# The copy of the second turning of retention queries, placed ahead of T4's low part on VectorE

### Which function is being tuned?

```python
h = rms_norm(x, g_pre)
proj = jnp.einsum('bsd,dc->bsc', h, w_in)
rq, rk, rv, rg, aq, ak, av, ag = jnp.split(proj, bounds, axis=-1)
# retention: chunks of 128 rows, 4 heads, a state of keys times values carried over chunks
scores = jnp.einsum('bnihd,bnjhd->bnhij', qc, kc) * intra_decay
kv = jnp.einsum('bnjhd,hj,bnjhe->bnhde', kc, zeta, vc)
...
att = swa_sink_attention(aq, ak, av, sinks)   # window of 128, with sinks
mixed = jnp.concatenate([ret * silu(rg), att * silu(ag)], axis=-1)
x = x + rms_norm(mixed @ w_out, g_post)
```

### What does the change do?

VectorE's list of work before the first pair is put in another order; nothing else is changed. The copy `keep_turned(3)`, the low part of P2's left side, the two small steps `row_var` and the sum s4 now stand ahead of T4's low part.

```diff
             make_s2(0)
             scale_a(0, 1)
             left_low("P6", 0)
+            keep_turned(3)
+            left_low("P2", 0)
+            row_var(4)
+            make_s4(0)
+            row_var(5)
             t4_low()
-            row_var(4)
-            left_low("P2", 0)
-            make_s4(0)
-            keep_turned(3)
-            row_var(5)
             left_low("P7", 0)
             pair_scales(1)
             for s in range(PAIRS):
```

### What did one profiled run look like?

One profiled execution on the slowest core, in us unless ns is written; L12 is line 12 of the kernel. 1 busy time (PEld: TensorE's weight loads), 2 busy tenths in 40 slices (PEclk: granted clock), 3 DMA queues, 4 the chain that ended last, 5 costly groups with the idle time before them and its releaser, 6 DMA issues.

```text
span 287.5 us, 4941 instructions; the slowest of 8 cores (286.8 to 287.5 us)
## 1 busy us (share of the span) xinstructions
PE 276.8 (96%) x1401; PEld 231.9 (81%) x1401; DVE 193.8 (67%) x414; ACT 158.7 (55%) x350; POOL 17.6 (6%) x25
## 2 busy tenths in 40 slices
PE   7999999999998999999999999999999999999991
PEld 7788888888886788887888887988888888789880
DVE  2767467999797566577659559576845945629453
ACT  3758796799483655655575277177337614422030
POOL 0000100004202010010001001001000000001100
PEclk9999999999999999999999999999999999999998
DMA  6999999942406324234213323320105034523502
GB/s 158 311 315 321 345 306 327 329 167 73 147 3 214 78 93 128 76 104 115 52 52 107 87 73 109 112 73 25 53 0 146 2 121 115 190 89 115 107 34 113
DMA packets 15065, 38.69 MB, mean 135 GB/s; under 512 B 1856, under 2 KB 1984, under 8 KB 15040
## 3 DMA queue, kind: packets, MB, share of 16 engines
q1 hardware_dynamic: 14896, 38.39, 44.1%
q10 hardware_dynamic: 144, 0.00, 0.0%
HBM read 37.34 MB, written 1.05 MB: 134 GB/s over the span
## 4 chain that ended last, share of the span: by engine, by line
PE 86%; DMA 4%; SPq 3%; DVE 2%; issue 2%; ACT 1%; DVEq 0%; POOLq 0%; ACTq 0%
PE proj L738 45%; PE proj L632 19%; PE proj L836 8%; PE ps_state L681 4%; DMA kv_sb<-x_turned 4%; SPq L463 3%; PE proj L779 3%; PE ps_pair L753 1%; PE ps_state L647 1%; PE ps_turn L675 1%; PE ps_pair L813 1%; PE ps_pair L816 1%; PE ps_turn L791 1%; PE ps_turn L766 1%; PE proj L703 0%
## 5 line engine op out<-in xcount | busy, mean ns | idle before, releaser
L738 PE MATMUL proj<-w_sb,x_sb 128*128 128x512 f32 x588 | 139.8, 394 | 0.3 <-ACT tok L1075 0.3
L738 PEld LDWEIGHTS proj<-w_sb,x_sb 128*128 128x128 f32 x588 | 108.6, 188 | 22.8 <-issue 0.8
L632 PE MATMUL proj<-w_sb,x_sb 128*128 128x512 f32 x240 | 55.5, 391 | 0.0
L632 PEld LDWEIGHTS proj<-w_sb,x_sb 128*128 128x128 f32 x240 | 44.8, 188 | 9.2
L1051 ACT CAST x_sb<-stage 128x512 fp32r<-128x512 f32 x35 | 21.1, 623 | 45.2 <-DVE stage L1345 45.2
L1375 DVE TENSOR_TENSOR x_sb<-stage,x_sb 128x512 fp32r<-128x512 f32 x35 | 23.6, 685 | 17.7 <-ACT x_sb L1051 17.7
L604 POOL TENSOR_TENSOR rs<-zs,minus_half 128x1 f32<-128x1 f32 x16 | 14.2, 897 | 186.0 <-DVE zs L1305 186.0
L1345 DVE SCALAR_TENSOR_TENSOR stage<-stage,gain,proj 128x128 f32<-128x128 f32 x48 | 13.4, 341 | 13.1 <-PE proj L703 13.1
L1025 ACT ACTIVATE stage<-stage,gain 128x128 f32<-128x128 f32 x56 | 17.8, 393 | 2.0 <-DMA stage<-x_turned 2.0
L926 ACT ACTIVATE stage<-stage 128x1024 f32<-128x1024 f32 x16 | 17.0, 1066 | 1.7 <-DMA stage<-x_rows 1.6
L1375 DVE TENSOR_TENSOR x_sb<-s_sb,x_sb 128x512 fp32r<-128x512 f32 x14 | 9.7, 691 | 7.4 <-ACT x_sb L1051 6.7
(11 more groups left out here) (164 smaller groups left out, 359.2 us busy)
## 6 DMA issues: line engine op xcount, KB each, us to landing
stage<-x_rows SPq DMA_DIRECT2D x18, 512.0 KB, 3.5
stage<-x_turned SPq DMA_DIRECT2D x28, 256.0 KB, 2.7
late<-first SPq DMA_DIRECT2D x8, 256.0 KB, 6.2
stage<-w_blocks SPq DMA_DIRECT2D x4, 512.0 KB, 9.3
late<-w_lates SPq DMA_DIRECT2D x4, 512.0 KB, 11.5
stage<-w_out_att SPq DMA_DIRECT2D x4, 512.0 KB, 4.3
stage<-w_out_ret SPq DMA_DIRECT2D x4, 512.0 KB, 3.6
stage<-first SPq DMA_DIRECT2D x6, 256.0 KB, 8.2
```

Of the source, the lines that this page charges most:

```text
L632: mm = nc.tensor.matmul(own_bank(b, t)[:, :], x_part(t, xp, k), w_part(b, wp, k), start=(k == 0 and xp + wp == 0), stop=(k == KT - 1 and x ...
L738: mm = nc.tensor.matmul(bank[:, :], left(g, xp)[:, k, :], w_sb[:, RIGHT_SLOT[p], wp, k, :], start=(p in ("P1", "P5", "P2") and k == 0 and ...
```

### How fast was the old version?

| what | value |
|---|---|
| time, median of 3 runs | 289.03 us (289.0 to 289.62) |
| the profiled execution: time, span of its slowest core | 289.29 us, 287.5 us |
| TensorE busy | 276.8 us, 96% |
| VectorE busy | 193.8 us, 67% |
| ScalarE busy | 158.7 us, 55% |
| chain that ended last, share of TensorE | 86% |

### What happened to the run time?

About level: a run takes 0.47% less time than it did.

Over 20 runs each the changed kernel took 288.39 us at the median and the kernel before 289.56 us. The ratio is 0.9953, 95% interval 0.9935 to 0.9972: 0.8 to 1.9 us faster (0.0028 and 0.0065 of 289.56). The median span of a core, over all cores and runs, went from 286.9 us (27 further executions of the kernel before, taken beside the experiments) to 285.9.

A forecast was written before the change was run, and what follows sets the result against it. TensorE, busy for 96% of the span, was taken to bound the kernel. Removing its 1.41 us wait, less 0.36 taken back, gives 1.05 us: 289.03 - 1.05 = 288.0 us, range 287.5 to 288.7.

The forecast's parts named there:

- the 1.41 us wait goes: TensorE's idle from 87.20 to 88.61 us, ahead of the turning of keys, goes as the copy starts near 84.6 us.
- T4's low part can come later for nothing: On VectorE it ends near 88.9 us instead of 86.5; its only reading product comes after 100 us, so no cost.
- not all stays: The turning after P5 waits until about 91.4 us instead of 92.1, a gain of only 0.7 of 1.41 us there.
- The sum: Gain of 1.41 - 0.36 = 1.05 us, from 289.03 to 288.0 us, with TensorE running without a gap after 94.85.
- The spreading of rho: On TensorE it moves from 91.86 to about 90.8 us, so the scaling at 92.36 moves up by 1.05 us.
- the last turning hangs on VectorE after that scaling: The turning at 95.90 us hangs on VectorE after the scaling at 92.36, so it moves to about 94.85.
- The level: Forecast time of the changed kernel: 288.0 us, from 289.03, with 287.5 to 288.7 us as the range.
- The way to the other side: Copy waits for TensorE, P7's low part and diagonal come a microsecond later: about 289.7 us; slower by over 0.2%: 0.04.

### Why was the prediction right, and where it was off?

The main cause of the measured gain: on TensorE the first turning of retention keys (turning 4) could not overwrite the turning bank until VectorE had copied out the second turning of retention queries. That copy stood behind T4's low part, 2.28 us long, and TensorE idled 1.41 us for it. Three runs show it. With the copy alone moved ahead, the whole 0.96 us that the change gains by the turning of the attention keys (turning 6, the last) was there on seven of eight cores; the time, at a ratio of 0.9968 (0.9935 to 1.0001), doesn't settle it by itself. With the other four steps moved and the copy left behind T4's low part, TensorE stood still for about 2 us instead and the kernel took 290.95 us against 289.56. With VectorE's order untouched, but the turning put into a free bank, the wait went and the kernel took 288.61 us.

- That the 1.41 us wait goes: it did, on all eight cores. The copy was forecast near 0.8 us after the start of its turning and came 0.77 after it. Three small steps of VectorE lay between T4's low part and the copy before, not four as the forecast counted; one variance step came behind the copy. Nothing hangs on that.
- That T4's low part can come later for nothing: right. Its product is far off, and with the low part early (its order of before, the turning in another bank) or late (the change) the later distances agree within 0.05 us. The Trainium skill, "PSUM — Partial Sum Buffer", section "Engine vs sequencer instructions", says that the queues of VectorE and ScalarE are strictly first in, first out. This trace agrees: before the change the copy's data had lain ready from 84.43 us and the copy started at 87.67, behind T4's low part and three small steps that no one needed yet.
- That not all stays: right, and this made the forecast. At the second turning of keys (turning 5, after the product P5), 0.7 us was forecast and 0.64 to 0.75 measured. The wait for the diagonal of rho (the scales that TensorE spreads by two matmuls), now 0.42 us, and the copy behind it took the rest; both stand behind P7's low part on VectorE, which waits for a cast on ScalarE. With the diagonal and the copy put ahead of that low part, in one execution, the turning came 0.45 us earlier still on six cores.
- The sum: 1.05 us was forecast, 1.41 less 0.36 taken back; 0.96 is the median of eight cores in the traces. Both terms were sized too small and their errors nearly cancelled, so that the two sums lie within 0.1 us is in part luck. The turning behind the wait moved up by 1.56 us and not 1.41: where nothing holds a turning, it starts 0.16 us ahead of the end that the row of the product before it shows, and that overlap came back too. Taken back were 0.60 us and not 0.36. The spreading of rho, forecast to move up by about 1.06 us, moved by 1.03 (from 8.03 to 7.00 us after the second turning of queries). Its two matmuls right after a wait took 0.46 us, where they had taken 0.39 in a running stream, and so the scaling behind them moved by 0.96 and not by 1.05 (8.53 to 7.57). This 0.09 us is what the forecast of the last turning missed.
- That the last turning hangs on VectorE after that scaling: right. In both kernels it starts 0.25 to 0.27 us after VectorE's copy of the turning before it has ended, on all eight cores, and it moved up by the same 0.96 us. The product ahead of it had moved up by only 0.63 us, so TensorE's wait there shrank from 0.48 to 0.14 us.
- The level: 288.0 us was forecast, from 289.03; over 20 runs the kernel before stands at 289.56 and the changed kernel at 288.39. The difference, 1.17 us, has an interval of 0.8 to 1.9, which holds both 1.05 and 0.96. The level was off by 0.4 us, as three runs had put the start of the sum 0.5 us low.
- The way to the other side, that the copy's own wait for TensorE would push P7's low part and the diagonal back by a microsecond, didn't happen. VectorE waited 0.30 us for the turning, and P7's low part still waited 0.35 us for ScalarE.

What the forecast had no term for is the clock. Taking the wait away may bring a little more than its length: over all executions a mean granted clock of 0.992 or less was seen on 9 of 216 cores before and 1 of 152 after, on 1 of 72 with the copy alone moved and 1 of 88 with the other bank, and on 26 of 88 when the wait was stretched to about 2 us. Without the executions that hold such a core the medians are 289.07 us before (19 left) and 288.33 after (18 left), 0.74 us apart. So part of the 1.17 us may be the clock; no run here isolates its share.

### What carries over to other kernels?

Where one bank is filled by TensorE and emptied by another engine, the emptying copy belongs at the earliest place where its data is ready, ahead of long work whose reader is far off; or give one of the fillings a free bank. Before booking a wait as won, follow the engine to its next two or three waits: here, of 1.56 us won, the next ones took back more than half at once (0.70 was left), and a later wait that shrank returned 0.26 us. In a kernel on eight cores, compare distances between rows on every core: they agreed within 0.02 us after the change, while the times of single executions spread by over one.

### What did the runs show of the hardware?

A wait of about 2 us can cost more than itself. With the four other steps moved and the copy further back, TensorE of core 7 idled 2.10 us, until 88.60 us. Its granted clock was 1.00 in the first microsecond behind the wait, and 0.66 and 0.59 in the stretches from 89 to 91 and from 91 to 93.5 us, which is time at the 1.2 GHz level mixed with time at 2.4 GHz. The twelve matmuls of P5 took 4.58 us instead of 3.02, and the clock was back at 1.00 from 93.5 us. Core 0 of the same execution idled 2.46 us and kept its full clock. So it befell some cores and not others: over eleven executions, 26 of 88 cores had a mean clock of 0.992 or less, against 9 of 216 with the wait of 1.4 us. Ten of the eleven had at least one such core. As the time is that of the slowest core, this is a likely reason that the median lost 1.39 us where the typical core lost 0.4 to 0.5 us by its distances; the eleventh execution still took 290.11 us, so it need not be the only one. The Trainium skill, "TensorE: Matmul & The Clock Gate", section "What's actually happening", says that the throttled state is the default and that activity releases it; this trace agrees in that the clock fell after an idle stretch, a microsecond after work had begun again, and came back while TensorE was busy.

GpSimd's power of a variance of the rows took 0.55 us where VectorE stood idle beside it (before, from 88.56 us), and 2.29 us where it began during T4's low part. The two GpSimd instructions of after (durations least, median, most):

```profile
L604 POOL TENSOR_TENSOR rs<-zs,minus_half x2: 862/1576/2291, 86.8 to 87.6; 128x1 f32<-128x1 f32 x2
```

The longer one began at 87.63 us and so ended near 89.92, 0.4 us after T4's low part (87.21 to 89.49). This followed VectorE's order in every profiled execution: 2.29 us on all 24 cores of the three kernels in which the second of the two powers begins during T4's low part, and 0.55 us on 23 of the 24 cores of the three in which T4's low part is over by then. GpSimd's spans are rough, but with the diagonal moved ahead VectorE's next step did wait 0.51 us for it. The Trainium skill, "SBUF — State Buffer", section "SBUF: two separate sides", says that VectorE and GpSimd share one pair of ports as an exclusive lock, which a VectorE operation with two inputs in SBUF takes against a GpSimd operation that reads SBUF; these rows agree in that the two don't run side by side, though no run here shows the ports themselves. In the changed kernel it is hidden by 0.5 us: the scales start at 90.45.
